# Memory keys and values moved beside the second head's attention, first head prepared over all PSUM banks, in a hybrid encoder layer on eight cores

## The chip, the cores and the metric

The kernel runs on the 8 cores of one Trainium2 chip. Each core takes one batch row and one quarter of the sequence (2048 of 8192 tokens) and needs nothing from another core. The metric is the device time of the slowest core in microseconds (us), as the median of several runs.

## The reference

One encoder layer of three residual parts: a mixer (RG-LRU beside multi-head latent attention, MLA), cross-attention into 256 memory tokens, and a ConvFFN. What the change touches:

```python
# MLA: 8 heads, 64 columns without and 32 with rotary embedding
q = (c_q @ w_uq).reshape(B_, S_, 8, 96)
kv = (c_kv @ w_ukv).reshape(B_, S_, 8, 64 + 64)
k = concat([k_nope, k_rope broadcast over heads])
q, k = rms_norm(q, q_norm), rms_norm(k, k_norm)      # then rotary on the last 32 of each
o = softmax(q k^T * 96**-0.5) v                      # over all 8192 keys
# memory cross-attention, 4 heads of 128
kv = rms_norm(mem, mem_norm) @ w_kv                  # mem: 256 tokens x 1024
k, v = kv[..., :512], kv[..., 512:]
k = rms_norm(k per head, k_norm)
```

The memory keys and values depend on mem and weights alone and are first used after the self-attention.

## The kernel before

The program of each core runs in stages, with a barrier of all five engines between them (`end_of_stage`). It is written engine by engine: each engine's function walks a list of steps, and semaphores join them, so the place of a step in the list is its place in the engine's queue.

1. **First stage** (`*_stage_a`): norm and input projection of all 8192 tokens, key latents `CKVN`, the rotated shared key in rows 64 to 128 of `KT[0]` and its squares in rows 0 to 32, query latents `CQN3`, and the LRU scans in 22 windows. The last windows walk backwards; their normed output is L1550.
2. **Memory stage**: SyncE loads the gain (broadcast) and mem, GpSimd issues the load of `w_mem_kv` (L715), ScalarE squares, VectorE scales, TensorE transposes (L646); then per head eight matmuls (L837), a sum of squares, a norm, a key (L1429), and two values (L845).
3. **Attention stage**. First the weights `w_uq` and `w_ukv` are loaded, `WQA4` gets its rotated columns (L1702, L1703), the rotary part of the key squares and of `KT[1]` is copied (L1707, L1708), and `rope_angles` (L1437) with ScalarE's sines (L1290) makes the table of the core's own 2050 tokens (2048 and a halo of 2) in five blocks of 410 on 32 partitions. Then the first head is prepared (`side_plan(0)`, walked at once), and after that 8 heads x 2 passes x 64 key tiles follow. For each key tile t TensorE issues two matmuls of scores (L939), ScalarE one exponential of 128x1024 (L1303) and TensorE two matmuls with the values (L949), two tiles later. Scores stand in banks 0 to 3, sums in 4 and 5; the preparation uses banks 6 and 7.
4. **Output, memory cross-attention and ConvFFN** (`*_stage_d`, `*_stage_e`), not touched but for where their tiles lie.

`side_plan(h)` (L432) lays the preparation of head h over the 128 tiles of head h-1: 16 triples of key piece k (one matmul of 512 columns, VectorE copies and squares it, L1744, L1746), value piece v (4 matmuls, L1755) and sum of squares kss (4 matmuls of one column, L1750), from tile 4 to 51; then rk (the reciprocal roots of the 8192 keys, 128x64, on ScalarE, L1307, L1309); five query blocks q, qss, qn, eight tiles apart; the halo scores hq, their exponential hx, and 64 matmuls hp of two columns (L1003). A piece starts only in a tile in which TensorE has no other piece. `attention_steps` (L470) puts each piece between a tile's scores and the values of the tile two before. In the same list VectorE's copy of a finished pass (step out, L1730) stands at the second tile of the next pass, its four reciprocals (rec) at tiles 8, 14, 20 and 26.

`side_ready` makes a piece wait until the last user of its bank is done. In qn VectorE waits for ScalarE's Ln and Exp of the block (L1152, L1154), which stand in ScalarE's queue behind that tile's exponential:

```python
elif what == "qn":                                   # VectorE, L1764
    dve.wait_ge(bq_rb.s, bq_rb.at(h, qi))            # for L1154 of ScalarE
    dve.tensor_tensor(out=QAF[:, 0:n], in0=QAF[:, 0:n], in1=QRB[:, 0:n], ...)
```

GpSimd's reciprocal root is a tensor_tensor with the operation pow and the exponent -0.5 (L640, on one column, in the memory stage).

## Time and profile before

| what | us |
|---|---|
| median of 3 runs | 2889.82 (2886.83 to 2891.96) |
| the profiled execution's own time | 2890.2 |
| its span on the slowest core, number 4 | 2888.5 |
| spans of the eight cores | 2879.6 to 2888.5 |
| TensorE clock granted, mean | 0.878 |
| busy: TensorE, VectorE, ScalarE, GpSimd | 2128.0, 1707.1, 1979.0, 262.9 |
| first exponential of attention starts | 946.7 |
| attention loop, 1024 exponentials | 946.7 to 2122.7 |

Busy time is the time in which an engine executes. A note in brackets behind a timeline row, as [5.79 <-PE psum L939], says how long the engine sat idle before that instruction and whose instruction ended the wait. The clock is the share of 2.4 GHz that TensorE was granted: 0.50 is 1.2 GHz. A group's mean is that of one instruction.

### The profile page before, as it was taken

To read this page: it belongs to the slowest core of one execution; us is meant where nothing else is said; L and a number is where in the kernel's file an instruction comes from. 1 tells how busy PE (TensorE), PEld (TensorE's weight loads), DVE (VectorE), ACT (ScalarE), POOL (GpSimd) and SP (SyncE) were. 2 spreads that over 40 slices of the span, in tenths; PEclk is the share of its full clock that TensorE was granted. 3 is DMA by queue.
4 is the path that set the end of the run, shared out by engine and by line. 5 is a ranking of instruction groups with operands and counts; after the bars stand their busy time and mean duration, and the time that the engine had idled before them with its cause. 6 is when DMAs were issued, how large, how long until landed. Compare 5 with 4: busy or idle time off the path is not lost.

```text
span 2888.5 us, 39744 instructions; the slowest of 8 cores (2879.6 to 2888.5 us)
## 1 busy us (share of the span) xinstructions
PE 2128.0 (74%) x11350; PEld 920.8 (32%) x11350; DVE 1707.1 (59%) x2928; ACT 1979.0 (69%) x2404; POOL 262.9 (9%) x309
## 2 busy tenths in 40 slices
PE   4444444463113989898989898989967969999985
PEld 1111111121011434343433333333324434555542
DVE  3577878899745444444444434442135649988975
ACT  4666666688521889898989898989954645444430
POOL 1222222233110000000000000000010001110100
PEclk9777777885555999999999999999989989999998
DMA  7221212230030000000000000013010205332306
GB/s 143 30 33 29 37 30 33 31 47 1 14 74 1 1 1 1 1 1 1 1 1 1 1 1 1 1 30 77 1 47 1 21 10 56 41 45 26 41 8 117
DMA packets 98335, 74.87 MB, mean 26 GB/s; under 512 B 56624, under 2 KB 89680, under 8 KB 98128
## 3 DMA queue, kind: packets, MB, share of 16 engines
q0 software_dynamic: 81936, 46.54, 12.4%
q1 hardware_dynamic: 16192, 25.78, 3.6%
q8 instruction: 104, 1.70, 0.2%
q14 instruction: 103, 0.84, 0.1%
HBM read 110.45 MB, written 8.39 MB: 41 GB/s over the span
## 4 chain that ended last, share of the span: by engine, by line
PE 44%; DVE 19%; ACT 17%; issue 12%; DMA 5%; DVEq 1%; POOL 1%; ACTq 0%; SPq 0%; POOLq 0%
ACT arena L1303 12%; PE psum L939 12%; PE psum L949 10%; PE psum L1095 7%; DVE arena L1538 4%; PE psum L1109 4%; DMA arena<-xt 3%; PE psum L863 2%; DVE arena L1876 2%; DVE arena L1652 2%; PE psum L1046 1%; DMA arena<-posk 1%; PE psum L1027 1%; PE psum L1029 1%; PE psum L878 1%
## 5 line engine op out<-in xcount | busy, mean ns | idle before, releaser
L1303 ACT ACTIVATE arena<-psum,arena 128x1024 bf16<-128x1024 f32 x1024 | 1064.3, 1111 | 75.9 <-PE psum L939 64.3
L939 PE MATMUL psum<-arena 128*128 128x512 bf16 x2048 | 615.4, 382 | 41.7 <-ACT arena L1303 38.8
L949 PE MATMUL psum<-arena 128*128 128x512 bf16 x2048 | 618.7, 384 | 34.9 <-DVE arena L1730 34.3
L1095 PE MATMUL psum<-arena 128*128 128x412 bf16 (+1 forms) x1760 | 323.9, 337 | 5.1 <-DVE arena L1876 1.8
L1401 ACT ACTIVATE arena<-psum,arena 128x410 f32<-128x410 f32 (+1 forms) x220 | 149.7, 692 | 258.8 <-PE psum L1095 218.9
L878 PE MATMUL psum<-arena 128*128 128x512 bf16 (+2 forms) x176 | 64.4, 478 | 339.5 <-ACT arena L1206 324.2
L1876 DVE SCALAR_TENSOR_TENSOR arena<-psum,arena 128x410 f32<-128x410 f32 (+1 forms) x440 | 274.8, 643 | 45.6 <-ACT arena L1401 21.2
L939 PEld LDWEIGHTS psum<-arena 128*128 128x128 bf16 x2048 | 163.4, 97 | 393.2 <-issue 313.7
L863 PE MATMUL psum<-arena 128*128 128x512 bf16 (+1 forms) x1008 | 250.0, 401 | 33.8 <-DVE arena L1503 13.2
L949 PEld LDWEIGHTS psum<-arena 128*128 128x128 bf16 x2048 | 168.2, 97 | 170.9 <-issue 47.4
L1095 PEld LDWEIGHTS psum<-arena 128*128 128x128 bf16 x1760 | 168.6, 97 | 147.8 <-issue 15.9
L1538 DVE SCALAR_TENSOR_TENSOR arena<-arena 128x512 f32<-128x512 f32 (+2 forms) x264 | 191.6, 728 | 25.5 <-DVE arena L1516 3.5
L1109 PE MATMUL psum<-arena 128*128 128x410 bf16 (+1 forms) x880 | 173.7, 338 | 13.3 <-DVE arena L1892 13.1
L863 PEld LDWEIGHTS psum<-arena 128*128 128x128 bf16 x1008 | 100.4, 106 | 185.0 <-issue 99.9
L1730 DVE COPY arena<-psum 128x512 f32<-128x512 f32 x32 | 20.7, 688 | 223.6 <-PE psum L949 221.7
L1186 ACT ACTIVATE arena<-arena 128x4096 bf16<-128x4096 bf16 x16 | 57.8, 3615 | 131.6 <-DMA arena<-xt 131.6
L1744 DVE CAST arena<-psum 64x512 bf16<-64x512 f32 x128 | 87.4, 683 | 95.7 <-PE psum L955 95.4
L878 PEld LDWEIGHTS psum<-arena 128*128 128x128 bf16 x176 | 14.3, 101 | 379.5 <-issue 371.2
L1768 DVE TENSOR_TENSOR arena<-arena 128x410 f32<-128x410 f32 x40 | 23.6, 589 | 167.6 <-ACT arena L1154 167.6
L791 POOL TENSOR_SCALAR arena<-arena 128x512 f32<-128x512 f32 (+2 forms) x88 | 89.4, 1024 | 262.6 <-DVE arena L1610 262.6
L1734 DVE RECIPROCAL arena<-arena 64x256 f32<-64x256 f32 x64 | 110.6, 1740 | 2.7 <-DVE arena L1778 1.2
L1109 PEld LDWEIGHTS psum<-arena 128*128 128x128 bf16 x880 | 82.8, 98 | 91.8 <-issue 32.8
(217 smaller groups left out, 2752.2 us busy)
## 6 DMA issues: line engine op xcount, KB each, us to landing
arena<-xt POOLq DMA_DIRECT2D x20, 1024.0 KB, 8.9
arena<-w_up POOLq DMA_DIRECT2D x44, 256.0 KB, 5.7
arena<-xt SPq DMA_DIRECT2D x4, 1640.0 KB, 9.0
out<-arena SPq DMA_DIRECT2D x16, 410.0 KB, 15.9
arena<-w_down POOLq DMA_DIRECT2D x22, 256.0 KB, 11.1
arena<-w_in SPq DMA_DIRECT2D x1, 3072.0 KB, 33.3
arena<-w_in SPq DMA_DIRECT2D x1, 2048.0 KB, 14.8
arena<-w_mem_kv POOLq DMA_DIRECT2D x1, 2048.0 KB, 20.2
```

Of the source, the lines that this page charges most:

```text
L791: pool.tensor_scalar(out=XC3[:, ct, 0:n], in0=tap_src(w, ct, 3), scalar1=PP[:, cwo + ct * 4 + 3:cwo + ct * 4 + 4], scalar2=ppc("cb", 4 * k ...
L863: ins = pe.matmul(ps[g % 2][:, 0:n], lhsT=w3[:, kc, u * 128:(u + 1) * 128], rhs=x_of(k)[:, kc, :], start=(kc == 0), stop=(kc == 7))
L878: pe.matmul(ps[4 + 2 * (ct % 2) + gate][:, 0:n], lhsT=WGL4[k % 2][:, ct, gate, :], rhs=XCB3[:, ct, 0:n], start=True, stop=True).then_inc(g ...
L939: ins = pe.matmul(ps[2 * (i % 2) + half], lhsT=kt[:, t * 128:(t + 1) * 128], rhs=qt[:, q0 + 512 * half:q0 + 512 * (half + 1)], start=True, ...
L949: ins = pe.matmul(ps[4 + half], lhsT=vv3[:, t, :], rhs=PT[i % 4][:, 512 * half:512 * (half + 1)], start=(t == 0), stop=(t == NKT - 1))
L1095: ins = pe.matmul(ps[g % 5][:, 0:n + 2], lhsT=WUP4[j % 4][:, kc, s, :], rhs=HNT3[:, kc, t0:t0 + n + 2], start=(kc == 0), stop=(kc == 7))
L1109: ins = pe.matmul(ps[5 + gd % 3][:, 0:n], lhsT=WDN[r % 2][jj][:, k * 128:(k + 1) * 128], rhs=ACTT[r % 2][jj][:, q0:q0 + n], start=(jj == 0 ...
L1303: act.activation(out=PT[i % 4], in_=psum[:, b:b + 1024], func=AF.Exp, scale=RK[h % 2][:, i % NKT:i % NKT + 1]).then_inc(ex.s, ex.tick(i))
L1401: act.activation(out=c_[:, 0:n], in_=ps[(2 * it + s) % 5][:, 1:n + 1], func=AF.Identity, scale=PP[:, fwo + 3 * chn + 1:fwo + 3 * chn + 2], ...
L1538: ins = dve.scalar_tensor_tensor(out=out, in0=tap_src(w, ct, tp), scalar=cw, in1=out, op0=ALU.mult, op1=ALU.add)
L1734: dve.reciprocal(out=RB[0:64, c], in_=OC[64:128, c]).then_inc(o_rec.s, o_rec.tick(Q, step[3]))
L1876: dve.scalar_tensor_tensor(out=c_[:, 0:n], in0=ps[g % 5][:, tp:tp + n], scalar=PP[:, fwo + 3 * chn + tp:fwo + 3 * chn + tp + 1], in1=c_[:, ...
```

## The change

- The memory stage and its barrier go. mem comes transposed from the host (`memt`) in one DMA by SyncE; the key half of `w_mem_kv` is loaded by GpSimd after the first stage, the value half after the last memory key. The work is laid into `side_plan(2)`, that is over the tiles of the second head (h = 1): mss (8 matmuls of 256 columns, sums of squares, which GpSimd squared as 128x2048 before), mtw (GpSimd's root of 128x256, then 8 VectorE products), four times mk (8 matmuls), mks (1 matmul), mkn (GpSimd's root of 128x256, then the key), and four times mv (8 matmuls of 256 columns).
- The first head is prepared by `prologue_steps`: keys in banks 0 and 1, values in 2 and 3, queries in 4, their sums in 5, halo and key sums in 7. VectorE copies keys and does the queries; ScalarE squares the keys and copies the values. Queries are woven between the keys. Its 64 halo matmuls hp move to the first tiles of head 0, eight in each of tiles 3 to 10, and the preparation of head 1 starts at tile 13 in place of 4.
- `w_uq` and `w_ukv` are loaded and rotated in the tail of the first stage. The own table is made there on all 128 partitions (four blocks of 512 packed, `own_angles`), two sines in place of ten, and unpacked by ten VectorE products (`own_tables`).
- The squares of the shared rotary key are summed once, in the first stage (64 matmuls of one column, `KRSS`), so a kss piece sums 64 rows and not 96, and the two copies L1707 and L1708 go off the start (the second one behind the prologue).
- rk moves from ScalarE's Ln and Exp to GpSimd's pow, for every head.

Core of the diff:

```diff
 def side_plan(h):
+    PE_PIECES = (..., "mss", "mk", "mks", "mv")
     t = 4
+    if h == 1:
+        for j in range(16):
+            at.setdefault(3 + j // 2, []).append(("hp", 0, j))
+            busy.add(3 + j // 2)
+        at.setdefault(12, []).append(("ho", 0))
+        t = 13
+    if h == 2:
+        put(4, "mss")
+        put(7, "mtw")
+        for j in range(4):
+            put(10 + 8 * j, "mk", j)
+            put(12 + 8 * j, "mks", j)
+            put(15 + 8 * j, "mkn", j)
+        for j in range(4):
+            put(46 + 3 * j, "mv", j)
+def prologue_steps():
+    order = [nqb - 1] + list(range(nqb - 1))
+    for kb in range(NKB):
+        yield ("k", 0, kb)
+        yield ("v", 0, kb)
+        if kb:
+            yield ("kss", 0, kb - 1)
+        if kb // 3 < nqb:
+            yield (("q", "qss", "qn")[kb % 3], 0, order[kb // 3])
+    yield ("kss", 0, NKB - 1)
+    yield ("rk", 0)
+    yield ("hq", 0)
 def attention_steps():
-    for _, steps in sorted(side_plan(0).items()):
-        yield from steps
...
 # SyncE
+sp.wait_ge(pj_out.s, pj_out.at(KB - 1, 5))
+sp.dma_start(out=PO[:, 0:512].bitcast(I32), in_=posk[3])
 end_of_stage(sp, 1)
-sp.dma_start(out=GBC, in_=gvec[2, :].partition_broadcast(128))
+sp.dma_start(out=XM3, in_=memt.rearrange("(k p) t -> p k t", p=128))
...
 # GpSimd, walking attention_steps
+def root(buf, n, done, *key):
+    pool.tensor_tensor(out=buf, in0=buf, in1=NEGH[:, 0:1].to_broadcast([128, n]), op=ALU.pow)
+root(RK[0], NKT, rk, 0)
+if what == "rk":
+    root(RK[h % 2], NKT, rk, h)
+    if h == 1:
+        pool.tensor_tensor(out=MEMT3, in0=XM3, in1=XM3, op=ALU.mult)
+elif what == "mtw":
+    root(MRB, MEM, ms_rb, "x")
+elif what == "mkn":
+    root(MKR, MEM, mk_rb, step[2])
+    if step[2] == 3:
+        pool.dma_start(out=WMH3, in_=w_mkv[:, 512:1024]...)
...
 # ScalarE
-elif what == "rk":
-    act.activation(out=RK[h % 2], in_=RK[h % 2], func=AF.Ln)
-    act.activation(out=RK[h % 2], in_=RK[h % 2], func=AF.Exp, scale=-0.5)
...
 # VectorE, walking attention_steps
+elif what == "mtw":
+    dve.wait_ge(ms_rb.s, ms_rb.at("x"))
+    for kc in range(8):
+        dve.scalar_tensor_tensor(out=MEMT3[:, kc, :], in0=XM3[:, kc, :], scalar=ppc("gme", kc), in1=MRB, ...)
+elif what == "mkn":
+    dve.wait_ge(mk_rb.s, mk_rb.at(j))
+    dve.scalar_tensor_tensor(out=KM3[:, j, :], in0=MKF, scalar=ppc("gmk"), in1=MKR, ...)
```

In what follows the rows are instructions in the order of one engine's queue; "waits" names the semaphores before one. **TensorE at the start of the first head's preparation.** Before (L845 is the memory's values, L955 a key piece, L970 a value piece, L963 a sum of squares):

```order
L841 MATMUL psum<-arena 128x256 [waits s_mk_sq]
L845 MATMUL psum<-arena 128x512 x16
L955 MATMUL psum<-arena 128x512 [waits s_stage_end,s_wqa,s_wukv_in]
L970 MATMUL psum<-arena 128x64 x4
L963 MATMUL psum<-arena 128x1 [waits s_side,s_bk_sq]
```

Now (L898 ends the first stage; L939, L947, L954 are the three pieces, L921 and L927 the queries and their sums; s_p_sq and s_p_v are ScalarE's squares and value copies):

```order
L898 MATMUL psum<-arena 128x2 x3
L939 MATMUL psum<-arena 128x512 [waits s_stage_end,s_wqa,s_wukv_in]
L947 MATMUL psum<-arena 128x64 x4
L921 MATMUL psum<-arena 128x410 x2
L939 MATMUL psum<-arena 128x512
L947 MATMUL psum<-arena 128x64 x4
L954 MATMUL psum<-arena 128x1 [waits s_p_sq]
L954 MATMUL psum<-arena 128x1 x3
L927 MATMUL psum<-arena 128x410 [waits s_bq_w]
```

The second key piece no longer waits for the first, and query work stands between keys. **VectorE at the pass boundary of the first head.** Before (L1768 to L1778 are qn of a query block, L1730 the copy out of the sums, on which the values of the new pass wait):

```order
L1768 TENSOR_TENSOR arena<-arena 128x410 [waits s_bq_rb]
L1770 TENSOR_SCALAR arena<-arena 64x410 [waits s_bq_w]
L1771 TENSOR_TENSOR arena<-arena 32x410
L1772 TENSOR_TENSOR arena<-arena 32x410
L1775 TENSOR_TENSOR arena<-arena 32x410 [waits s_bq_w]
L1778 COPY arena<-arena 32x410 [waits s_bq_w]
L1730 COPY arena<-psum 128x512 [waits s_side,s_pv]
```

Now (L1848 is the copy out, L1795 the first of qn):

```order
L1786 COPY arena<-psum 128x410 [waits s_bq_mm]
L1788 TENSOR_TENSOR arena<-arena 96x410 [waits s_side]
L1848 COPY arena<-psum 128x512 [waits s_pv]
L1848 COPY arena<-psum 128x512
L1795 TENSOR_TENSOR arena<-arena 128x410 [waits s_bq_rb]
```

The copy out moved ahead of the qn; in the second head (h = 1) it does too, in the later heads the old order stays. **VectorE around a memory key of the second head**, now (L1901 mks, L1906 mkn behind GpSimd's root, L1862 and L1864 a key piece, L1874 a value piece, L1869 kss, L1852 a reciprocal of the last pass):

```order
L1901 TENSOR_SCALAR arena<-psum 128x256 [waits s_mk_ss]
L1862 CAST arena<-psum 64x512 [waits s_bk_mm]
L1864 TENSOR_TENSOR arena<-arena 64x512 [waits s_side]
L1874 CAST arena<-psum 128x4x64 [waits s_bv_mm]
L1852 RECIPROCAL arena<-arena 64x256 [waits s_acc_out]
L1906 SCALAR_TENSOR_TENSOR arena<-arena 128x256 [waits s_mk_rb]
L1869 TENSOR_TENSOR arena<-psum,arena 128x4 [waits s_side,s_bk_ss]
```

Before, none of the three instructions L1901, L1906 and the root stood in this stage.

## Rows read from the trace of the kernel before

**Rows 1.** The stretches: us from:to, busy us of each engine, TensorE clock, DMA share, GB/s

```profile
787.40:863.40 76.00, 12.61 (x73) 7.27 (x73) 32.90 (x64) 15.23 (x29) 11.37 (x8) 0.59 0.41 83
863.40:946.70 83.30, 26.88 (x285) 13.62 (x286) 48.51 (x110) 7.86 (x14) 0.00 (x0) 0.50 0.00 1
946.70:2122.70 1176.00, 1086.21 (x6101) 428.21 (x6099) 467.57 (x868) 1100.19 (x1115) 3.15 (x4) 0.98 0.04 7
1020.00:1030.00 10.00, 4.79 (x22) 1.69 (x21) 4.31 (x8) 4.46 (x6) 0.00 (x0) 0.68 0.01 2
```

**Rows 2.** Timeline, end of the first stage: start us, us, engine, line, work, [idle before]

```profile
783.65 2.31 DVE L1550 SCALAR_TENSOR_TENSOR arena<-arena 128x408 bf16<-128x408 f32 x4 [2.57 <-ACT arena L1261]
...
787.95 0.94 POOL L715 DMA_DIRECT2D arena<-w_mem_kv  x1 [39.56 <-DVEq L614]
```

**Rows 3.** Groups by line up to 787 us: work, count, busy us, mean ns

```profile
L1688 DVE CAST arena<-arena 128x512 int32<-128x512 f32 x8 | 3.9, 488 | 0.4
...
L1283 ACT ACT_TABLE_LOAD x4 | 5.1, 1283 | 20.2 <-DVE arena L1692 20.2
...
L1272 ACT ACTIVATE arena<-arena 32x512 bf16<-32x512 f32 x16 | 10.0, 627 | 0.4
```

**Rows 4.** Timeline, preparation of the first head

```profile
903.98 0.68 DVE L1744 CAST arena<-psum 64x512 bf16<-64x512 f32 x1 [0.29 <-PE psum L955]
...
906.84 0.59 DVE L1760 COPY arena<-psum 128x410 f32<-128x410 f32 x1 [0.56 <-PE psum L978]
907.53 0.58 DVE L1762 TENSOR_TENSOR arena<-arena 96x410 bf16<-96x410 f32 x1
...
908.86 0.60 ACT L1152 ACTIVATE arena<-psum,arena 128x410 f32<-128x410 f32 x1 [0.59 <-PE psum L985]
...
910.21 0.59 DVE L1768 TENSOR_TENSOR arena<-arena 128x410 f32<-128x410 f32 x1 [2.09 <-ACT arena L1154]
...
913.30 0.26 DVE L1778 COPY arena<-arena 32x410 bf16<-32x410 bf16 x1
```

**Rows 5.** The chain of waits, last step before the first exponential

```profile
942.74 1.86 PE psum L1003 x64
```

**Rows 6.** Timeline of ScalarE in attention

```profile
979.95 27.28 ACT L1303 ACTIVATE arena<-psum,arena 128x1024 bf16<-128x1024 f32 x25 [0.25 <-issue]
1007.13 0.25 ACT L1307 ACTIVATE arena<-arena 128x64 f32<-128x64 f32 x1
...
1030.34 1.11 ACT L1303 ACTIVATE arena<-psum,arena 128x1024 bf16<-128x1024 f32 x1 [5.79 <-PE psum L939]
...
1074.40 26.24 ACT L1303 ACTIVATE arena<-psum,arena 128x1024 bf16<-128x1024 f32 x26 [0.17 <-issue]
...
1178.80 1.12 ACT L1303 ACTIVATE arena<-psum,arena 128x1024 bf16<-128x1024 f32 x1 [5.57 <-PE psum L939]
```

**Rows 7.** Timeline of VectorE at the first head's pass boundary

```profile
1022.64 0.59 DVE L1768 TENSOR_TENSOR arena<-arena 128x410 f32<-128x410 f32 x1 [4.86 <-ACT arena L1154]
```

**Rows 8.** VectorE in the attention loop, groups by line

```profile
L1734 DVE RECIPROCAL arena<-arena 64x256 f32<-64x256 f32 x60 | 104.1, 1742 | 2.7 <-DVE arena L1778 1.2
```

**Rows 9.** Timeline of TensorE in a stretch of key pieces

```profile
1100.07 0.59 PE L939 MATMUL psum<-arena 128*128 128x512 bf16 x2
1100.50 0.38 PE L955 MATMUL psum<-arena 128*128 128x512 bf16 x1
```

**Rows 10.** Groups of GpSimd over the span

```profile
L640 POOL TENSOR_TENSOR arena<-arena 128x1 f32<-128x1 f32 x2 | 1.1, 559 | 11.9 <-DVE arena L629 11.9
```

**Rows 11.** Timeline, GpSimd and VectorE together after attention

```profile
2137.80 2.92 POOL L742 TENSOR_TENSOR arena<-arena 128x1640 bf16<-128x1640 bf16 x1 [1.82 <-PE psum L1017]
...
2139.09 3.74 DVE L1806 SCALAR_TENSOR_TENSOR arena<-arena 128x410 bf16<-128x410 bf16 x4 [6.28 <-ACT arena L1326]
...
2169.94 2.30 DVE L1806 SCALAR_TENSOR_TENSOR arena<-arena 128x410 bf16<-128x410 bf16 x4
```

**Rows 12.** DMA issues: KB each, us to landing

```profile
arena<-w_mem_q POOLq DMA_DIRECT2D x1, 1024.0 KB, 10.5
```

More of the change, by code:

```diff
@@ L812, in pool_stage_a @@
                         gates_in(s)
+                if i == NL - 2:
+                    pool.wait_ge(pj_mm.s, pj_mm.at(KB - 1, 5))
+                    for c2 in range(2):
+                        pool.dma_start(out=WQA4[:, c2, :, 0:96], in_=w_uq[c2 * 128:(c2 + 1) * 128, :].rearrange("p (h c) -> p h c", h=8)).then_inc(
+                            wuq_in.s, wuq_in.tick16(c2))
+                    pool.dma_start(out=WUKV, in_=w_ukv).then_inc(wukv_in.s, wukv_in.tick16("w"))
                 if 0 <= i < NL and wins[i][0] == "fwd":
@@ L922, in pe_stage_a, with pe_q @@
                     gates(i + 1, (0, 1))
-        def pe_stage_b(pe):
+                if i == NL - 2:
+                    pe.wait_ge(krsq.s, krsq.at(K1 - 1))
+                    pe.wait_ge(pj_out.s, pj_out.at(KB - 1, 5))
+                    for t in range(NKT):
+                        ins = pe.matmul(ps[0][:, t:t + 1], lhsT=KT[0][0:32, t * 128:(t + 1) * 128], rhs=ONESB[0:32, 0:1], start=True, stop=True)
+                    ins.then_inc(kr_mm.s, kr_mm.tick("all"))
+        def pe_q(pe, h, qi, bank):
+            q0, n = qblocks[qi]
+            for c2 in range(2):
+                ins = pe.matmul(bank[:, 0:n], lhsT=WQA4[:, c2, h, :], rhs=CQN3[:, c2, q0:q0 + n], start=(c2 == 0), stop=(c2 == 1))
+            ins.then_inc(bq_mm.s, bq_mm.tick(h, qi))
@@ L1631, in dve_stage_a @@
                     slot_angles(dve, late_rope)
+                if i == NL - 1:
+                    dve.wait_ge(kr_mm.s, kr_mm.at("all"))
+                    dve.tensor_scalar(out=KRSS, in0=ps[0][:, 0:NKT], scalar1=96.0 * EPS, scalar2=None, op0=ALU.add).then_inc(kr_w.s, kr_w.tick("all"))
+                if i == NL:
+                    own_angles(dve)
+                    dve.wait_ge(wuq_in.s, wuq_in.at(1))
+                    for c2 in range(2):
+                        dve.tensor_copy(out=WQA4[:, c2, :, 96:112], in_=WQA4[:, c2, :, 80:96])
+                        ins = dve.tensor_copy(out=WQA4[:, c2, :, 112:128], in_=WQA4[:, c2, :, 64:80])
+                    ins.then_inc(wqa.s, wqa.tick("rot"))
                 if 0 <= i < NL:
@@ L1696, in slot_angles, with dve_q @@
             dve.wait_ge(rtab.s, rtab.at("gainc", s))
-        def dve_stage_b(dve):
-            r = slice(64, 96)
-            dve.wait_ge(wuq_in.s, wuq_in.at(1))
-            for c2 in range(2):
-                dve.tensor_copy(out=WQA4[:, c2, :, 96:112], in_=WQA4[:, c2, :, 80:96])
-                ins = dve.tensor_copy(out=WQA4[:, c2, :, 112:128], in_=WQA4[:, c2, :, 64:80])
-            ins.then_inc(wqa.s, wqa.tick("rot"))
+        def dve_q(dve, h, qi, bank):
+            n = qblocks[qi][1]
+            dve.wait_ge(bq_mm.s, bq_mm.at(h, qi))
+            dve.tensor_copy(out=QAF[:, 0:n], in_=bank[:, 0:n]).then_inc(side.s, side.tick("q", h, qi))
+            dve.wait_ge(side.s, side.at("q", h, qi))
+            dve.tensor_tensor(out=SQQ[0:96, 0:n], in0=QAF[0:96, 0:n], in1=QAF[0:96, 0:n], op=ALU.mult).then_inc(
+                bq_w.s, bq_w.tick(h, qi, "sq"))
@@ L1705, in dve_stage_b, with dve_halo_scores, dve_prologue @@
+        def dve_halo_scores(dve, h):
+            dve.wait_ge(hs_mm.s, hs_mm.at(h))
+            dve.wait_ge(rk.s, rk.at(h))
+            for q in range(2):
+                ins = dve.tensor_tensor(out=PHS.rearrange("p (t q) -> p t q", q=2)[:, :, q],
+                                        in0=ps[7][:, 0:2 * NKT].rearrange("p (t q) -> p t q", q=2)[:, :, q], in1=RK[h % 2], op=ALU.mult)
+            ins.then_inc(side.s, side.tick("hq", h, 0))
+        def dve_prologue(dve):
             dve.tensor_tensor(out=GQK[0:64], in0=ppc("gq", 0, slice(0, 64)), in1=ppc("gk", 0, slice(0, 64)), op=ALU.mult).then_inc(
@@ new lines, in dve_prologue @@
+            for step in prologue_steps():
+                what = step[0]
+                if what == "k":
+                    kb = step[2]
+                    dve.wait_ge(bk_mm.s, bk_mm.at(0, kb))
+                    dve.tensor_copy(out=KT[0][0:64, kb * 512:kb * 512 + 512], in_=ps[kb % 2][0:64, :]).then_inc(side.s, side.tick("k", 0, kb))
+                elif what == "q":
+                    dve_q(dve, 0, step[2], ps[4])
+                elif what == "qn":
+                    dve_qn(dve, 0, step[2])
+                elif what == "rk":
+                    dve.wait_ge(bk_ss.s, bk_ss.at(0, NKB - 1))
+                    dve.wait_ge(kr_w.s, kr_w.at("all"))
+                    dve.tensor_tensor(out=RK[0], in0=ps[7][:, 0:NKT], in1=KRSS, op=ALU.add).then_inc(side.s, side.tick("rk", 0))
+                elif what == "hq":
+                    dve_halo_scores(dve, 0)
```

508 lines of the change are left out of this document (271 added, 237 removed).

## The prediction

> **What bounds the kernel now.** I read the views in this order: the stretches, the timeline of the start, ScalarE's timeline inside attention, then GpSimd's groups. The stretches show two kinds of time [rows 1]. From 787.4 to 946.7 us, 159.3 us long, no engine is busy for more than three fifths of either stretch, and TensorE's mean clock is 0.59 and then 0.50, that is mostly 1.2 GHz: first the memory stage, the weights and the table of the own tokens (76.0 us), then the first head's preparation (83.3 us). All of it is a chain of short work and hops between engines. From 946.7 to 2122.7 us ScalarE is busy 1100 of 1176 us: the exponentials bound it. With no side piece 26 of them take 26.24 us, 1.01 each; beside key, value and sum pieces 25 take 27.28, 1.09 each [rows 6], since TensorE then has hardly any time left. And about once a head ScalarE stands idle some 5.7 us (5.79 and 5.57 in the first two heads) [rows 6]. That is VectorE's order: at the pass boundary it waits 4.86 us for a query block's Exp [rows 7] ahead of the copy that frees the sums.
>
> **The change, part by part.** The sum is against the profiled execution, 2890.2 us with a span of 2888.5; it lies 0.4 above the median of 2889.82, so no correction is made.
>
> *Tail of the first stage.* VectorE gets nine operations of 128x514 for the angles at about 0.49 [rows 3] with nine hops of 0.1, 5.3 us; the rotated columns, some 0.8; ten table products, 4.2; one small read of the sums, 0.2: 10.5 in all. VectorE idled 2.57 us there [rows 2], which takes a part of it; ScalarE's two sines bring one more table load of 1.28 on the way out and one back [rows 3], of which I count one half. Between 7.5 and 13 I take 8.5, the low side, as the sines run beside VectorE's last products. The stage that ended before GpSimd's issue at 787.95 [rows 2] now ends at 796.4. The 64 rotary sums on TensorE cost nothing: it idles in these windows; without that cover they would cost the 1.86 us that 64 such matmuls took [rows 5]. The three weight loads are issued some 30 us ahead of their use, on a GpSimd queue with nothing behind them, and SyncE's two position loads follow nothing that anyone waits for.
>
> *Preparation of the first head.* Three key blocks and one query block make a cycle, and VectorE, which waits for ScalarE inside it, sets its length [rows 4]: key 0.68; query copy and square, 1.27 with its hop; then 1.1 until the third key block is ready, because TensorE does the query's sum (0.5 at the low clock) and that key (0.5) only behind the square; key 0.68; then ScalarE in its order: square of the keys 0.63 [rows 3], value copy, about 0.4 (an estimate from the 0.60 of a wider read), and Ln and Exp, 1.35 from 908.86 to 910.21, with a hop 2.45; then the rest of the query block, 910.21 to 913.56, 3.35. Together 9.5, five times 47.6. Ahead of it 0.6. Behind it key 15, its square and sum, the sum's read: 2.0; then halo scores on TensorE (1.9 [rows 5]) beside GpSimd's root of 64 columns; two products and the halo exponential, 0.9, with hops 5.0 in all. The first exponential starts at 796.4 + 53.2 = 849.6 in place of 946.7: **-97**. GpSimd's memsets lie under it. If the cycle took only VectorE's own work it would be 6.7 and the gain 14 more; a cycle of 12 would give 12 back.
>
> *Inside attention.* (a) The 64 halo matmuls of head 0 come to the first tiles, four of which run at the low clock: +1.5, between nothing and the 1.86 of [rows 5] twice. (b) Head 1 is now prepared from tile 13 and head 2 with memory pieces between, so its first queries come at tiles 61 and 65 and the qn of a block no longer stands ahead of the copy at tile 65. Two of seven stalls go: -11.4 [rows 6]. The other five stay. What is late next there is only the ordinary hop from the copy to TensorE, two tiles later. (c) rk leaves ScalarE: about 0.5 a time with the gap around it [rows 6], seven times: -3.4. (d) Memory pieces: 72 matmuls of 256 columns and 4 of the same width for sums. Two matmuls of 512 columns follow each other to the next work in 0.43 us, 1100.07 to 1100.50 [rows 9], so one of 256 takes 0.107, the 76 take 8.1 us. A bare tile leaves 1.01 - 0.85 = 0.16 us of TensorE; 13 pieces take 13 more tiles, 2.1 us. The rest is on the path, since the key pieces around them leave nothing: +6.0, from 4 to 8.
>
> *(e) GpSimd's roots.* The only row with this operation is one column in 0.56 us [rows 10]; nothing shows what a column more costs. The low bound is the multiply of 1640 columns in 2.92, 1.8 ns a column [rows 11], which gives 1.0 us for 256 columns; the high bound is the whole 0.56 less a bare start of 0.1, 0.46 us a column, 118 us. I take 13 ns, 4.0 us for 256 and 1.4 for 64, near the low end because it is the same instruction on the same engine, some seven times a multiply because pow is more than one. Call it P. Who waits: VectorE in mtw and four mkn, behind it the key, value and kss pieces, behind those TensorE and then ScalarE.
> For mkn: mks is in tile 12, v3 in tile 17 needs VectorE past mkn, and ScalarE still has tile 17's scores: seven tiles of 1.07 less half a one, 7.0 us. Of it go mks and its read with hops 0.9, work behind the root on VectorE, and 1.1 for TensorE to reach the next scores. The work behind the root is 0.6 if VectorE can do its other steps meanwhile, and 3.2 if not (key square, value copy, a reciprocal of 1.74 [rows 8], the key). So the stall is P less 4.4, or P less 1.8.
> The trace decides between the two: four VectorE products of two SBUF operands took 3.74 us while GpSimd's multiply was running until 2140.72, and 2.30 alone [rows 11]. The 1.44 more is most of the 1.63 that GpSimd still had to go. So VectorE's square is held. The Trainium skill, "SBUF — State Buffer", section "SBUF: two separate sides", says that the pair of ports shared by the two engines is locked for a whole instruction, also by a VectorE operation with two SBUF inputs against a GpSimd one that reads SBUF, and with that the trace agrees. By that rule the sum is as below; by a pair that is not shared it would be 8.8 less, 2797.
> With P = 4.0: mkn 4 x 2.2 = 8.8; mtw, with eight products of about 0.4 behind the root, P less 0.2, 3.8; mv0 waits for the value half of the weights, issued behind the last root, landing 10.5 later like the load of the same size [rows 12], while its tile comes some 10.5 after mks3: P and 0.7, 4.7; the squares of mem on GpSimd (2048 columns, 3.7) hold the square of head 1's first query: 2.5. Together +19.8. With P = 1 it is 5.0, with P = 8 it is 43.8, and more where a long idle time brings TensorE's clock down: in the 10 us around the first stall it is 0.68 against 0.98 for the loop [rows 1].
>
> **Sum:** 2890.2 - 97.1 + 1.5 - 11.4 - 3.4 + 6.0 + 19.8 = 2805.6; I say **2806 us**. A measurement of this kernel tells about 0.2% from no change, some 6 us.
>
> **The rivals.**
> - *GpSimd's root becomes the wait that takes the place of the stage (slower than before).* Place: mtw and the four mkn of the second head. Price: about six times P and 5 us. The rest of the change gains 104 us, so it decides from P = 16, some 60 ns a column. At 0.1 us a column (P = 26) the stalls are 161 us and the time is about 2950. For it: only one column is timed. Against it: 0.56 us for a whole instruction, the engine's start in it, hardly leaves 60 ns for a column once a loop runs. Chance 0.05.
> - *The root is dear but not that dear,* P from 8 to 16: 2830 to 2887. Chance 0.13.
> - *The root is cheap,* P near 1 to 2, as a multiply: 5.0 to 7.8 in place of 19.8, so 2791 to 2794, and 2785 if the preparation's cycle is 8.3. Chance 0.30.
> - *The memory work is not hidden and the preparation pairs badly:* if ScalarE's two in-order jobs stretch the cycle to 12 us, and the tail of the first stage takes 13, then 12 + 4.5 come back: 2822 with the same P. Chance 0.12.
> - *The change does not do what it says:* the prologue's order serialises on one bank as before, 83 us stay, and only the memory stage and the table are gained: some 2840. The instruction order shows two banks for keys, so 0.02, with another 0.02 for no change at all from causes not seen.
> - The forecast, P from 2 to 8: 2794 to 2830, chance 0.36.
>
> **The numbers.** The likeliest case gives 2806. The range takes in the cheap root with a quick cycle (2785, and 4 below it) and P = 8 with its clock loss (2830 and up to 15, five waits of 3): 2781 to 2845. Left out are most of P above 8, the serial case and a gain beyond the cheap root, near 0.2. Faster by over 0.2%: all but the slower rival and the no-change case, 0.93; within 0.2%: 0.02; slower: 0.05.
>
> **What would show it.** The first exponential near 850, the barrier near 796. A group of GpSimd tensor_tensor of 128x256, five times, with a mean near 4.0: its mean is P. VectorE idle before the first memory product (mtw) near 3.5 and before the four mkn products near zero to 2. No idle time of 5.7 us in ScalarE at the pass boundary of the first two heads, and still five of them later. Head 1's 128 tiles longer by 20 us than those of head 3, but for its stall. The forecast is wrong in its main term if the first exponential is past 860, in (e) if that mean is below 2 or above 8, and in (b) if the two stalls are still there. After 2122 nothing should differ.

## The result and the profile after

The changed kernel is slower: the median is 3011.9 us against 2888.7 for the kernel before on the same chip, ratio 1.043 (95% interval 1.041 to 1.045). The forecast was 2806. Here and below, executions in which one die was over 1% longer than the other at a lower TensorE clock are left out.

| | before | after |
|---|---|---|
| the profiled execution's own time, its span | 2890.2, 2888.5 | 3014.5, 3012.9 |
| first exponential | 946.7 | 861.4 |
| attention loop | 1176.0 | 1393.4 |
| from there to the end | 765.8 | 758.1 |

Against the forecast, the first exponential comes 85.3 us earlier in place of 97.1, and the loop is 217.4 longer in place of 12.5. The last line is no effect of the change. From the last exponential to VectorE's last product it is 740 to 744 us on every core, before and after; what differs is the stores behind it, which take 15 to 26 us from core to core.

The stretches of the kernel after, as in [rows 1] (time, busy time and number of instructions of each engine, TensorE's clock, DMA): the preparation, the attention loop, and 40 us inside it.

```profile
core 7: us, PE busy (x) PEld busy (x) DVE busy (x) ACT busy (x) POOL busy (x), PEclk, DMA share, GB/s
798.50:861.40 62.90, 24.85 (x227) 14.24 (x227) 32.24 (x61) 19.80 (x44) 18.41 (x4) 0.50 0.16 34
861.40:2254.80 1393.40, 1107.30 (x6239) 446.59 (x6239) 487.32 (x901) 1100.14 (x1102) 286.93 (x18) 0.91 0.04 8
1025.00:1065.00 40.00, 0.20 (x1) 0.00 (x0) 3.17 (x8) 1.47 (x2) 36.72 (x1) 0.55 0.00 0
```

ScalarE does the same 1100 us of work in the loop as before and idles 293 in place of 76. In the 40 us of the last row every engine but GpSimd stands nearly all the time; VectorE's 3.17 us are the products behind the root, from 1061.83 on. GpSimd's groups of the kernel after, with the shapes apart:

```profile
L707 POOL TENSOR_TENSOR arena<-arena 128x256 f32<-128x256 f32 x5 | 205.6, 41113 | 111.2 <-DVE arena L1884 76.5 <-DVE arena L1901 34.7
L707 POOL TENSOR_TENSOR arena<-arena 128x64 f32<-128x64 f32 x8 | 84.3, 10533 | 830.6 <-DVE arena L1869 787.4 <-DVE arena L1833 43.1
```

A root of 256 columns takes 41.1 us, one of 64 columns 10.5. The difference over 192 columns is 30.6 us, that is 0.159 us a column, and 0.34 us are left as a start; one column would then take 0.50, near the 0.56 of [rows 10]. ScalarE's timeline around the first two memory roots, and the same in VectorE's, which waits for GpSimd and has the key, value and sum pieces behind it:

```profile
1067.53 1.11 ACT L1381 ACTIVATE arena<-psum,arena 128x1024 bf16<-128x1024 f32 x1 [41.06 <-PE psum L990]
1070.56 7.65 ACT L1381 ACTIVATE arena<-psum,arena 128x1024 bf16<-128x1024 f32 x7 [1.91 <-PE psum L990]
...
1116.76 1.11 ACT L1381 ACTIVATE arena<-psum,arena 128x1024 bf16<-128x1024 f32 x1 [38.55 <-PE psum L990]
```

```profile
1021.91 0.42 DVE L1864 TENSOR_TENSOR arena<-arena 64x512 bf16<-64x512 bf16 x1
1022.25 0.41 DVE L1874 CAST arena<-psum 128x256 bf16<-128x256 f32 x1
1061.83 3.25 DVE L1889 SCALAR_TENSOR_TENSOR arena<-arena 128x256 bf16<-128x256 f32 x8 [39.17 <-POOL arena L707]
...
1073.65 0.42 DVE L1864 TENSOR_TENSOR arena<-arena 64x512 bf16<-64x512 bf16 x1
1073.99 0.41 DVE L1874 CAST arena<-psum 128x256 bf16<-128x256 f32 x1
1074.43 1.75 DVE L1852 RECIPROCAL arena<-arena 64x256 f32<-64x256 f32 x1
1113.57 0.48 DVE L1906 SCALAR_TENSOR_TENSOR arena<-arena 128x256 bf16<-128x256 f32 x1 [37.39 <-POOL arena L707]
```

Such idle times stand five times in ScalarE's second head (41.06, 38.55, 37.57, 38.38, 38.60): 194.2 us. GpSimd's own rows, the roots and the squares of mem:

```profile
850.04 10.55 POOL L707 TENSOR_TENSOR arena<-arena 128x64 f32<-128x64 f32 x1 [43.15 <-DVE arena L1833]
929.99 10.51 POOL L707 TENSOR_TENSOR arena<-arena 128x64 f32<-128x64 f32 x1 [69.40 <-DVE arena L1869]
940.48 3.61 POOL L718 TENSOR_TENSOR arena<-arena 128x2048 bf16<-128x2048 f32 x1
1020.61 41.11 POOL L707 TENSOR_TENSOR arena<-arena 128x256 f32<-128x256 f32 x1 [76.52 <-DVE arena L1884]
1072.35 41.11 POOL L707 TENSOR_TENSOR arena<-arena 128x256 f32<-128x256 f32 x1 [10.63 <-DVE arena L1901]
```

The first memory root starts at 1020.61 and VectorE's product that waits for it at 1061.83, 41.2 us later, so GpSimd's durations can be taken as they stand here. The Trainium skill, "Perfetto Trace Analysis", section "GPSIMD Engine Instruction", advises to distrust them and to time by the start-to-start spacing of consecutive instructions. Here the two agree: the root of 929.99 is reported as 10.51 us, and GpSimd's next instruction starts 10.49 after it.

A table that groups all runs well is the length of each head: 128 tiles from ScalarE's first exponential of a head to that of the next, the median of the eight cores (the first exponential's own start in the first column). The runs below add to it. They were made on three chips, and each ratio is to the kernel before beside that run, 2889.4 to 2892.6 us.

| | first exp. | head 0 | head 1 | heads 2 to 6, sum | time, median | ratio to before |
|---|---|---|---|---|---|---|
| before | 943.8 | 150.0 | 149.1 | 747.1 | 2888.7 | |
| after | 856.6 | 153.5 | 356.8 | 750.2 | 3011.9 | 1.043 (1.041 to 1.045) |
| mem_act | 853.9 | 153.5 | 165.8 | 749.7 | 2826.0 | 0.978 (0.977 to 0.980) |
| all_act | 846.4 | 148.9 | 165.8 | 753.2 | 2818.2 | 0.977 (0.972 to 0.982) |
| mem_mul | 854.6 | 153.5 | 158.7 | 750.1 | 2819.7 | 0.976 (0.974 to 0.979) |
| mem_far | 857.0 | 153.5 | 158.0 | 750.0 | 2819.2 | 0.977 (0.973 to 0.980) |
| quarter_root | 855.2 | 153.5 | 203.4 | 749.8 | 2862.8 | 0.991 (0.989 to 0.993) |
| sq_early | 855.2 | 149.0 | 164.6 | 751.9 | 2822.1 | 0.976 (0.974 to 0.977) |
| b_shift | 945.5 | 146.7 | 145.6 | 731.4 | 2867.4 | 0.991 (0.990 to 0.993) |
| b_shift_rec | 944.5 | 143.5 | 142.5 | 715.3 | 2846.9 | 0.985 (0.983 to 0.986) |
| best | 848.4 | 145.2 | 145.1 | 725.0 | 2765.5 | 0.956 (0.954 to 0.957) |
| best_lean | 847.4 | 145.2 | 145.1 | 719.6 | 2756.5 | 0.954 (0.952 to 0.956) |

### The profile page after: what moved, and what is told of

Its sections match the earlier page's. It is cut to its first block, busy times and chain, and to the rows that moved or that the text cites. A ratio compares the mean times of both kernels' runs of the same rounds, so it can differ in the third digit from the quotient of the medians.

```text
span 3012.9 us, 39770 instructions; the slowest of 8 cores (3002.5 to 3012.9 us)
## 1 busy us (share of the span) xinstructions
PE 2137.5 (71%) x11422; PEld 935.7 (31%) x11422; DVE 1687.1 (56%) x2876; ACT 1979.0 (66%) x2394; POOL 554.6 (18%) x321
## 4 chain that ended last, share of the span: by engine, by line
PE 43%; DVE 19%; ACT 13%; issue 12%; POOL 8%; DMA 4%; DVEq 1%; ACTq 0%; SPq 0%; POOLq 0%
PE psum L990 11%; PE psum L1002 10%; ACT arena L1381 9%; POOL arena L707 7%; PE psum L1168 6%; DVE arena L1585 5%; PE psum L1182 4%; DMA arena<-xt 3%; PE psum L851 2%; DVE arena L2002 2%; DVE arena L1710 2%; PE psum L866 1%; PE psum L1119 1%; DMA arena<-posk 1%; PE psum L1100 1%
## 5 line engine op out<-in xcount | busy, mean ns | idle before, releaser
L707 POOL TENSOR_TENSOR arena<-arena 128x64 f32<-128x64 f32 (+1 forms) x13 | 289.8, 22295 | 941.7 <-DVE arena L1869 787.4
L990 PEld LDWEIGHTS psum<-arena 128*128 128x128 bf16 x2048 | 167.3, 98 | 395.7 <-issue 314.0
L1002 PEld LDWEIGHTS psum<-arena 128*128 128x128 bf16 x2048 | 167.0, 98 | 158.4 <-issue 37.1
L1168 PEld LDWEIGHTS psum<-arena 128*128 128x128 bf16 x1760 | 169.1, 97 | 147.4 <-issue 15.9
L1023 PE MATMUL psum<-arena 128*128 128x64 bf16 x448 | 31.6, 193 | 189.3 <-DVE arena L1869 189.3
L851 PEld LDWEIGHTS psum<-arena 128*128 128x128 bf16 x1008 | 100.0, 105 | 182.9 <-issue 96.7
L1848 DVE COPY arena<-psum 128x512 f32<-128x512 f32 x32 | 20.6, 687 | 204.1 <-PE psum L1002 202.9
L866 PEld LDWEIGHTS psum<-arena 128*128 128x128 bf16 x176 | 14.4, 102 | 382.3 <-issue 374.0
L755 POOL DMA_DIRECT2D arena<-w_up x44 | 38.7, 891 | 472.7 <-PE psum L1168 378.1
L1862 DVE CAST arena<-psum 64x512 bf16<-64x512 f32 x112 | 76.2, 680 | 87.2 <-PE psum L1008 87.1
## 6 DMA issues: line engine op xcount, KB each, us to landing
out<-arena SPq DMA_DIRECT2D x16, 410.0 KB, 11.3
```

What stands on the lines that cost most here:

```text
L707: pool.tensor_tensor(out=buf, in0=buf, in1=NEGH[:, 0:1].to_broadcast([128, n]), op=ALU.pow).then_inc(done.s, done.tick(*key))
L851: ins = pe.matmul(ps[g % 2][:, 0:n], lhsT=w3[:, kc, u * 128:(u + 1) * 128], rhs=x_of(k)[:, kc, :], start=(kc == 0), stop=(kc == 7))
L866: pe.matmul(ps[4 + 2 * (ct % 2) + gate][:, 0:n], lhsT=WGL4[k % 2][:, ct, gate, :], rhs=XCB3[:, ct, 0:n], start=True, stop=True).then_inc(g ...
L990: ins = pe.matmul(ps[2 * (i % 2) + half], lhsT=kt[:, t * 128:(t + 1) * 128], rhs=qt[:, q0 + 512 * half:q0 + 512 * (half + 1)], start=True, ...
L1002: ins = pe.matmul(ps[4 + half], lhsT=vv3[:, t, :], rhs=PT[i % 4][:, 512 * half:512 * (half + 1)], start=(t == 0), stop=(t == NKT - 1))
L1168: ins = pe.matmul(ps[g % 5][:, 0:n + 2], lhsT=WUP4[j % 4][:, kc, s, :], rhs=HNT3[:, kc, t0:t0 + n + 2], start=(kc == 0), stop=(kc == 7))
```

## The experiments

**1. The memory's roots to ScalarE (mem_act).**

```diff
 # GpSimd
-elif what == "mtw": root(MRB, MEM, ms_rb, "x")
-elif what == "mkn": root(MKR, MEM, mk_rb, step[2])
 # ScalarE
+elif what == "mtw": act_root(act, MRB, ms_rb, "m", "x")        # Ln, then Exp with scale -0.5
+elif what == "mkn": act_root(act, MKR, mk_rb, "n", step[2])
```

> The memory's five roots of 256 columns go to ScalarE as Ln and Exp; the roots of 64 columns and everything else stay as in the changed kernel. Theory A: what stands in ScalarE five times in the second head is the 41.1 us of one pow on GpSimd, less 2.5 us of cover, and nothing else. Then the five idle times (41.06, 38.55, 37.57, 38.38, 38.60, together 194) and some 8 us of small waits at a low clock behind them go, and ten short ScalarE instructions cost about 5: 3013 - 194 - 8 + 5 = about 2816, between 2806 and 2822. Theory B: the memory pieces are placed too close to each other for any engine, so each hand-over still costs 2 to 4 us: 2825 to 2840. Theory C: the pieces on TensorE and VectorE themselves cost more than a root: above 2850.

Measured 2826.0. The five long idle times are gone, 3011.9 - 2826.0 = 186 us. For these theory A has the cause. The time itself is 4 us above A's range and inside B's, and shorter waits, as B has them, are left: in the second head ScalarE still has waits of 3.6, 1.6 and 1.5 us at these steps, and some nine others of 0.5 to 1.0.

**2. All roots to ScalarE (all_act).** The same edit for the eight roots of 64 columns.

> As the run before it, and the eight roots of 64 columns go to ScalarE too. Theory A: of these only the first, 10.55 us ahead of the first exponential, was on the path. It becomes about 1.2 with its hop, -9.3; the seven others lay beside other work and now cost ScalarE about 0.5 each, +3.4. So about 6 us faster than the run with only the memory's roots moved: about 2810. Theory B: the 10.5 us roots also delay something in each head (a halo row, a lock on VectorE); then it is over 15 us faster than that run.

Measured 2818.2, 8 us less than mem_act, between A and B and much nearer to A. Five of its six executions took 2815.5 to 2819.4 us and one 2851.9, which is why its interval is wide. The first exponential comes 7.5 us earlier; in heads 2 to 6 each root costs 0.7, (753.2 - 749.7) / 5. Head 0 is 4.6 us shorter, which neither theory had; experiment 6 takes that up. The start of this kernel's loop in ScalarE's timeline, with the first root as its Ln and Exp:

```profile
846.51 0.26 ACT L1206 ACTIVATE arena<-arena 128x64 f32<-128x64 f32 x1 [0.62 <-DVE arena L1842]
846.86 0.26 ACT L1208 ACTIVATE arena<-arena 128x64 f32<-128x64 f32 x1
849.14 0.31 ACT L1366 ACTIVATE arena<-arena 128x128 bf16<-128x128 f32 x1 [2.02 <-DVE arena L1821]
849.49 2.12 ACT L1381 ACTIVATE arena<-psum,arena 128x1024 bf16<-128x1024 f32 x2
```

**3. A multiply in the power's place (mem_mul).**

```diff
-pool.tensor_tensor(out=buf, in0=buf, in1=NEGH..., op=ALU.pow)
+pool.tensor_tensor(out=buf, in0=buf, in1=NEGH..., op=ALU.mult)    # in the memory's five
```

> The memory's five instructions on GpSimd stay where they are, in the same shape and with the same waits, but are a multiply in place of the power, so the roots of the memory are left out. Theory A: the price is that of the power; a multiply of 256 columns takes about 0.8 us, the five idle times fall to under 2 us each, and the time is about 2812 (2804 to 2822). Theory D: it is the place, a round trip from VectorE to GpSimd and back behind other work: the five idle times stay over 5 us each, and the time is above 2835.

The memory's roots are left out and every wait stays. Measured 2819.7, and no idle time of the second head is over 2.3 us. GpSimd's group of this run in that head:

```profile
L707 POOL TENSOR_TENSOR arena<-arena 128x256 f32<-128x256 f32 x5 | 3.0, 610 | 116.1 <-DVE arena L1884 76.9 <-DVE arena L1901 39.1
```

So neither the trip to GpSimd nor the place of the waits costs much; the operation does. Theory D falls. Head 1 is 7.1 us shorter than with ScalarE's ten short instructions (158.7 against 165.8).

**4. The same roots with distance (mem_far).**

```diff
-if h == 2:
-    ...
+if h == 2:
+    put(4, "mss"); put(50, "mtw")
+if 3 <= h <= 6:
+    put(4, "mk", h - 3); put(6, "mks", h - 3); put(55, "mkn", h - 3)
+if h == 7:
+    for j in range(4): put(16 + 3 * j, "mv", j)
```

> All roots stay on GpSimd with their power. Only the table of pieces changes: the memory's sum and scaling stand in the second head's tiles 4 and 50, one key block in each of the next four heads with its root's product 49 tiles behind its sum, the values in the last. 46 to 49 tiles are over 49 us, more than 41. Theory A (a wait on order alone): no idle time over 5 us is left but the ordinary one at the pass boundary, GpSimd's five roots still take 41.1 each, and the time is about 2814 (2800 to 2826). Theory E, the one on record in the forecast's sum: a power holds VectorE's operations of two SBUF inputs as a multiply does; then VectorE's squares stand behind each root for up to 41 us and the time stays near 3000.

Measured 2819.2. GpSimd's five roots are as dear as in the changed kernel:

```profile
L708 POOL TENSOR_TENSOR arena<-arena 128x256 f32<-128x256 f32 x5 | 205.6, 41114 | 410.3 <-DVE arena L1902 333.9 <-DVE arena L1885 76.5
```

No engine waits long for them: apart from the 3.9 us that experiment 6 explains, no idle time of ScalarE in the loop is over 2.3 us. So 206 us of root on an idle engine cause no long wait when 46 to 49 tiles stand between the request and the use; with three tiles between them they cause 194 us of waits. One thing the table hides: heads 2 to 6 are as long as in the changed kernel, 750, although their pass boundary's waits of 5.6 to 5.9 us are gone here too, since the memory's pieces ahead move the query's scaling from tile 65, where the copy out stands, to tile 67 or 69. Waits of 0.4 to 2.1 us, 7.5 to 11.3 us a head in all, stand there in their place, so this run does not show what the memory's pieces cost; no run isolates these waits. Theory E falls: a power doesn't hold VectorE. The changed kernel's own rows showed it: VectorE's square of two SBUF inputs at 1021.91 ran in 0.42 us while the root of 1020.61 to 1061.72 was running. This run's four executions spread over 2815 to 2834 us.

**5. The law in P (quarter_root).** `root(MKR[:, 0:MEM // 4], MEM // 4, ...)`, and so for MRB; the other 192 columns stay without a root.

> The changed kernel with the memory's five roots over 64 of their 256 columns (the root of the other 192 is left out); everything else as it is. The forecast's law of the waits, with its lengths refitted to the 41.1 us roots: the scaling's wait is P, a key block's P - 2.8. With P = 10.5 that is 10.5 + 4 x 7.7 = 41 us over the run with multiplies (2820), less some 4 of small waits that they contain: 2857, ratio 0.989 (0.986 to 0.992), faster than before. The forecast's slower rival decided at P = 16; by this law it is P of about (2890 - 2820 + 15) / 5 = 17. If the wait is not linear in P (a low clock after each long one, or a piece late only from some length on) it is outside that range.

Measured 2862.8. ScalarE's timeline in the second head:

```profile
1033.96 1.12 ACT L1381 ACTIVATE arena<-psum,arena 128x1024 bf16<-128x1024 f32 x1 [10.47 <-PE psum L990]
...
1052.55 1.12 ACT L1381 ACTIVATE arena<-psum,arena 128x1024 bf16<-128x1024 f32 x1 [7.96 <-PE psum L990]
...
1070.40 1.12 ACT L1381 ACTIVATE arena<-psum,arena 128x1024 bf16<-128x1024 f32 x1 [6.98 <-PE psum L990]
...
1090.02 1.11 ACT L1381 ACTIVATE arena<-psum,arena 128x1024 bf16<-128x1024 f32 x1 [7.79 <-PE psum L990]
...
1107.94 1.12 ACT L1381 ACTIVATE arena<-psum,arena 128x1024 bf16<-128x1024 f32 x1 [8.01 <-PE psum L990]
```

The five waits are 41.2 us, the number expected; the time is 6 us above the expected 2857, within its range for the ratio. Between this run and the changed kernel the time rises by 149.1 us for 30.6 us of P, 4.9 us for each. A straight line through the two crosses the kernel before (2890.5 beside this run) at P = 10.5 + 27.7 / 4.9 = 16.2 us.

**6. The squares of mem where VectorE idles (sq_early).** From mem_act:

```diff
+pool.wait_ge(kt_rope.s, kt_rope.at("copy"))
+pool.tensor_tensor(out=MEMT3, in0=XM3, in1=XM3, op=ALU.mult)   # ahead of the loop
 for step in attention_steps():
-    if h == 1: pool.tensor_tensor(out=MEMT3, ...)
```

> The kernel with the memory's roots on ScalarE, and in it GpSimd's squares of mem (2048 columns, 3.61 us) stand right behind the first head's preparation, where VectorE is idle for 11 us, instead of at its query blocks. Theory F: the idle time of 3.94 us of ScalarE at the first head's 73rd tile is VectorE's product of two SBUF inputs, which took 3.79 us in place of 0.58 while GpSimd's squares ran, and it is not the pass boundary's stall. Then no product of a query block takes over 0.7 us, 3.94 and 0.70 are gone from the first head, its 128 tiles take 149 us in place of 153.5, and the time is 4 to 5 us lower. Theory G: it is the copy at the pass boundary behind the first query's chain: the idle time stays where it is.

Theory F holds: no product of a query block is held, and head 0 takes 149.0 in place of 153.5. The time is 3.9 lower, about the 4 to 5 expected, but that rests on two executions (2820.3 and 2824.0) on another chip than mem_act's; heads 2 to 6 are 2.2 longer, which nothing here explains. In the changed kernel VectorE's timeline beside the squares (940.48 to 944.09 on GpSimd), and ScalarE's wait behind it, are

```profile
939.46 0.58 DVE L1798 TENSOR_TENSOR arena<-arena 32x410 f32<-32x410 f32 x1
940.05 0.58 DVE L1799 TENSOR_TENSOR arena<-arena 32x410 f32<-32x410 f32 x1
940.73 3.79 DVE L1802 TENSOR_TENSOR arena<-arena 32x410 bf16<-32x410 f32 x1
```

```profile
948.39 1.11 ACT L1381 ACTIVATE arena<-psum,arena 128x1024 bf16<-128x1024 f32 x1 [3.94 <-PE psum L990]
```

and in this run, with a root of 64 columns running on GpSimd from 929.55 to 940.07,

```profile
939.02 0.58 DVE L1805 TENSOR_TENSOR arena<-arena 32x410 f32<-32x410 f32 x1
939.61 0.58 DVE L1806 TENSOR_TENSOR arena<-arena 32x410 f32<-32x410 f32 x1
940.30 0.58 DVE L1809 TENSOR_TENSOR arena<-arena 32x410 bf16<-32x410 f32 x1
```

GpSimd's multiply held VectorE's product of two SBUF inputs until it ended; its power held none.

**7. Step (b) on the kernel before (b_shift, b_shift_rec).**

```diff
-t = 4
+t = 13 if h else 4                                     # both
-if Q >= 1 and t in (8, 14, 20, 26):                    # b_shift_rec alone
+rec = (8, 14, 22, 30) if p else (8, 14, 20, 26)
+if Q >= 1 and t in rec:
-if Q >= 1 and t == 30:
+if Q >= 1 and t == (34 if p else 30):
```

> The kernel before, with one number changed: the preparation of heads 1 to 7 begins in tile 13 in place of 4, as the change does it for its first head. The forecast's theory of step (b): the idle time of 5.57 to 5.9 in ScalarE once a head is a query's chain ahead of the copy at the pass boundary; with no query's scaling between the last tile of the pass and that copy all seven go, -39.7. Theory H, read from the changed kernel: wherever a reciprocal of 1.75 us stands in VectorE's order between the scaling of one query block and the copy of the next, TensorE waits 1.77; the old order has none, this one has two a head, seven heads: +24.8. Together -15, the time 0.995 of before (2870 to 2880), with 14 idle times of 1.77 and no 5.6. If only step (b)'s theory holds: 0.986.

> As the run before it, and in the second pass of each head the last two reciprocals and the product come in tiles 22, 30 and 34 in place of 20, 26 and 30, so none stands between the scaling of one query block and the copy of the next. Theory H: both kinds of idle time are gone, about -40 against the kernel before, ratio 0.986 (0.983 to 0.989). If a reciprocal's place does not matter it is as the run before it.

The first gives 2867.4 and 0.991, where 2870 to 2880 and 0.995 were expected; the second 0.985, within its range. VectorE's timeline of the first (a query block's scaling ends, a reciprocal, the copy of the next block), and ScalarE's:

```profile
1045.72 0.26 DVE L1778 COPY arena<-arena 32x410 bf16<-32x410 bf16 x1
1046.15 1.75 DVE L1734 RECIPROCAL arena<-arena 64x256 f32<-64x256 f32 x1 [0.17 <-DVE arena L1778]
1047.82 0.52 DVE L1760 COPY arena<-psum 128x410 f32<-128x410 f32 x1
```

```profile
1050.53 2.12 ACT L1303 ACTIVATE arena<-psum,arena 128x1024 bf16<-128x1024 f32 x2 [1.78 <-PE psum L939]
...
1061.80 2.12 ACT L1303 ACTIVATE arena<-psum,arena 128x1024 bf16<-128x1024 f32 x2 [1.78 <-PE psum L939]
```

The idle times at the pass boundary are gone, and two of 1.78 a head stand in their place; with the reciprocals moved those go too. Head 0 is 150.0 us long before, 146.7 in the first and 143.5 in the second: 3.2 for two waits of 1.78, as theory H says. Over the seven heads the second is 44.9 us shorter than the kernel before, whose seven long waits add up to 39.6 and the second waits of 1.0 to 1.3 behind five of them to 6.0, on the profiled core.

**8. All parts together (best).** The first root of 64 columns on ScalarE, the squares early, heads 1 to 7 prepared from tile 13 with the reciprocals of b_shift_rec, and

```diff
+if h == 2: put(4, "mss"); put(99, "mtw")
+if 3 <= h <= 6: put(4, "mk", h - 3); put(6, "mks", h - 3); put(99, "mkn", h - 3)
+if h == 7:
+    for j in range(4): put(4 + 2 * j, "mv", j)
 # GpSimd: the memory's roots at the steps mss and mks, not at mtw and mkn
```

> All parts together: the changed kernel with the first root of 64 columns on ScalarE, the others on GpSimd; the squares of mem where VectorE is idle; heads 1 to 7 prepared from tile 13 with the reciprocals of the run before it; the memory's sum in tile 4 and its scaling in tile 99 of the second head's plan, one key block in each of the next four (sum in tile 6, its root begun there, product in tile 99), the values in tiles 4 to 10 of the last. From the run with all roots on ScalarE, 2818: first exponential the same, -7 for the memory's ten short instructions off ScalarE, -3.5 for the roots of 64 columns, -28 for five idle times of 5.6, -9 for five of 1.77: about 2771, ratio 0.959 (0.956 to 0.965). If the roots of 41 us hold anything, idle times over 5 us stand in heads 2 to 6 and it is above 2800.

Measured 2765.5, ratio 0.956, at the low edge of the expected range: faster than both kernels. Its loop takes 1145.3 us, against 1176.0 before and 1393.4 in the changed kernel, and TensorE has the full clock throughout (columns as in the stretches above):

```profile
854.50:1999.80 1145.30, 1080.54 (x6241) 439.91 (x6239) 485.68 (x901) 1099.08 (x1101) 286.93 (x18) 1.00 0.05 10
```

GpSimd is as busy as in the changed kernel, 286.9 us, and no idle time of ScalarE in the loop is over 0.8 us.

**9. The memory's matmuls (best_lean).** `for kc in range(1)` in place of 8, in mk and mv: 56 of the 64 matmuls are left out.

> The combined version with one of eight matmuls of each memory key and value block (56 of the 64 left out), all waits, copies and pieces kept. Forecast's step (d): matmuls of 256 columns at 0.107 us each are what the memory pieces cost, the tiles having no room: 56 x 0.107 = -6.0 against 2766 (2760). Theory I: the memory's cost of about 12 us over seven heads is mostly that a piece takes a tile, its copy and its sums on VectorE; then it is -3 or less (2763 and above).

The heads shrink by 5.4 us in all (725.0 to 719.6 for heads 2 to 6, the others not), near step (d)'s 6.0; the time by 9.0; of the rest 1.0 is an earlier start, and 2.6 are not explained. The two runs were on different chips, and the kernel before beside them differs by 2.1 (2892.6 and 2890.5). Theory I is not borne out as it was put: the matmuls cost what (d) says. But they are only a part. Against b_shift_rec the seven heads of best are 145.2 + 145.1 + 725.0 - 143.5 - 142.5 - 715.3 = 14.0 longer, although best has no root on ScalarE in them. Of these, 1.7 are in head 0, which has no memory piece (but now the halo's matmuls); 12.3 are in the six others. The matmuls account for 5.4 of them, and what the rest is, no run isolates.

## Why the prediction was wrong

The step that failed is (e), the price of GpSimd's root. The forecast took 13 ns a column between bounds of 1.8 ns and 0.46 us; it is 159 ns, twelve times that, and P is 41.1 in place of 4.0. The reason given, "the same instruction on the same engine", took some seven times a multiply for the measure of a power; a power of 128x256 takes 41.1 us in the changed kernel and a multiply 0.61 in the same place (experiment 3), 67 times less. The case that happened is the first rival, to which the forecast gave 0.05 because 0.56 us for a whole instruction "hardly leaves 60 ns for a column". It leaves 159. The bounds themselves held it, 1.8 and 460 ns; the point of decision, 60 ns, lay inside them, and an eighth of the upper bound deserved more than a twentieth of the chance. The rival's point of decision, P = 16, lies beside the 16.2 of experiment 5, with luck: it took six waits of P where five were measured, and by the sum's own formula for (e), 6 P - 4.2, the gain of 104.4 is used up only at P = 18.1. The sign set for (e), a mean above 8, showed at once; the one set for the main term, a first exponential past 860, showed as well (861.4), but for the root's and the first stage's sake, as the next points say.

The other steps, against what was measured:

- *Tail of the first stage, +8.5.* GpSimd's load behind the barrier moved from 787.95 to 799.03, by 11.1 us. In this execution the first stage ran 2.1 us late already (its second last normed output, L1597 there, starts at 780.84 and not at 778.77), so the change's share is 9.0:

```profile
799.03 0.88 POOL L702 DMA_DIRECT2D arena<-w_mem_kv  x1 [46.25 <-DVEq L643]
```

- *Preparation, cycle 9.5 us.* In VectorE's timeline of the kernel after (key copies) it is 847.63 - 838.10 = 9.53:

```profile
838.10 0.68 DVE L1825 CAST arena<-psum 64x512 bf16<-64x512 f32 x1 [0.17 <-DVE arena L1805]
...
847.63 0.68 DVE L1825 CAST arena<-psum 64x512 bf16<-64x512 f32 x1 [0.17 <-DVE arena L1805]
849.65 0.23 DVE L1833 TENSOR_TENSOR arena<-psum,arena 128x64 f32<-128x64 f32 x1 [1.34 <-PE psum L954]
860.70 0.36 DVE L1812 TENSOR_TENSOR arena<-psum,arena 128x64 f32<-128x64 f32 x2 [10.81 <-POOL arena L707]
```

The first exponential is at 861.4, not 849.6. Of the 11.8 us, 9.15 are the first root (10.55 for 1.4), 2.1 the late first stage and 0.5 its tail. In all_act, with that root on ScalarE, it is at 849.5.
- *(a) and (b), +1.5 and -11.4.* The two idle times of 5.79 and 5.57 are gone, as said, yet head 0 is 3.5 us longer. In their place came what the forecast called "only the ordinary hop": a wait of 3.94 and one of 0.70 from the squares (experiment 6), and two of 1.77 in each of the two heads from a reciprocal in front of a query's copy (experiment 7), with a third of 1.4 in the second. In head 0 these four make 8.2 us for 5.8, so some 1.1 of the 3.5 are left for (a), near its 1.5. (b) brought next to nothing here; the five others stayed, 5.57 to 5.92.
- *The squares of mem, +2.5.* They hold VectorE as the rows [rows 11] said, but a product of the query block and not its square, and the wait is 3.94.
- *(c), -3.4.* A root on ScalarE does cost 0.7 us a head (experiment 2), but heads 2 to 6 of the kernel after are not shorter than before, 750.2 against 747.1. What took these five roots' 3.5 and 3.1 more is open: no run isolates it.
- *(d), +6.0.* The matmuls' part is about that (experiment 9). The six heads with memory pieces are 12.3 us longer in best than in b_shift_rec, so the pieces may well cost more in all, but the two kernels differ in other things too.
- *The waits in (e).* For mtw "P less 0.2" gives 40.9 and 41.06 was measured. For mkn the forecast took P less 1.8, 39.3, with VectorE's square held, and had P less 4.4, 36.7, without. Measured are 37.6 to 38.6, P less 2.8. The held square is refuted (experiments 4 and 6): the cover is 2.8 with everything free. For mv0 it took P and 0.7, where only 1.16 us of wait for the load was left: the load is issued behind a root that VectorE and ScalarE have already waited out, so P was counted twice. TensorE's row at mv0:

```profile
1271.39 1.03 PE L1076 MATMUL psum<-arena 128*128 128x256 bf16 x8 [1.16 <-DMA arena<-w_mem_kv]
```

- *The sum.* With P = 41.1 the forecast's own formula gives 2785.8 + 6 x 41.1 - 4.2 = 3028, and 3037 with the 9.15 of the first root, against 3014.5 of the profiled execution. The structure carries only roughly: 41 are counted once too often, and the misses of (b) and (c), the late start and the five cheaper waits of a key block lie about it.
- *Clock after long waits, "up to 15".* At most some 4 are seen: the second head is 198.1 us longer than in mem_mul, and the five waits are 194.2 of it. In the 40 us at the first root, in which TensorE does next to nothing, its granted clock is 0.55.
